# VectorE writes a weight block's low part ahead of two merges, and clears the sum of squares earlier, in a hybrid recurrent trunk

## The chip, the cores and the metric

The kernel runs on one core of a Trainium2 chip. The metric is the device time of one launch in microseconds (us), the median over several launches. Lower is better.

## The reference, cut to what matters

A trunk of two layers works on 544 tokens of width 1024: a prompt of 512 tokens and 8 sequences of 4 tokens, with the same weights. Each layer is a feed-forward block, a mixer of three branches, and a second feed-forward block:

```python
x = x + 0.5 * _swiglu(_rmsnorm(x, p['norm_ffn1']), p['w_ffn1_in'], p['w_ffn1_out'])
xn = _rmsnorm(x, p['norm_mix'])
...                                    # y_ml (mLSTM), y_gla (gated linear attention)
xc, cb1 = _causal_conv(lx, cb0, p['w_conv'], p['b_conv'])
h_lru, h1 = _rglru(xc, ...)            # r, i: two gates, each a product of xc with a 128x128 block
y_lru = h_lru * jax.nn.gelu(ly)
gm = jax.nn.sigmoid(mgate).reshape(B, T, N_BRANCH, D_MODEL)
merged = gm[:, :, 0] * y_ml + gm[:, :, 1] * y_gla + gm[:, :, 2] * y_lru
x = x + merged @ p['w_out']
x = x + 0.5 * _swiglu(_rmsnorm(x, p['norm_ffn2']), p['w_ffn2_in'], p['w_ffn2_out'])
```

The change lies at the seam between the third branch (the LRU) and the product with `w_out`.

## The kernel before, in words

**Products in three passes.** A float32 product is made of a high and a low part of both operands: high times high, high times low, low times high. The high part is a rounded copy that ScalarE (ACT) writes, the low part is the rest, which VectorE (DVE) subtracts. TensorE (PE) can start on a weight block only when both parts lie in SBUF.

**Weight blocks.** The weights come in blocks of 128x2048 floats (1024 KB), numbered through the whole kernel, into two slots, 0 and 1, in turn. SyncE (SP) loads a block into `stage` once the low part of the block two before it is written (`split_done`). ACT writes `wh` (`split_hi`, line 969) when the load has landed and PE has finished with the block that held the slot; it signals `hi_done`. DVE writes `wl` (`split_lo`, line 1449) after `hi_done` and signals `split_done`, for which PE waits ahead of the block. Each block feeds two output tiles, one in the PSUM pair `stream_a`, one in `stream_b`; a tile is 8 K-tiles of 6 matmuls. A tile that is finished must be taken out of PSUM by DVE (`tile_free`) before PE may write that pair again.

**The LRU stage.** A layer has four LRU pairs (`lru_pair`), each with three weight blocks: `lx`, `ly` and the branch gate. All engines' orders are written out by hand and are strict. In `lru_pair` on DVE, `take_x` and `conv` make the convolution, `decayed` and `recur` the recurrence, and `merge(v)` (lines 2182 to 2190) combines the three branches of channel tile v in five instructions: two products, a sum, and the high (`mh`) and the low part (`ml`) of `merged`, signalled by `m_ready`. In the first three pairs of a layer the merges are left over to the next pair. In the last pair both run at its end. `split(b)` inside a pair is `split_lo` of block b of the pair's count: `split(2)` is the branch gate's block, `split(3)` and `split(4)` are the next two blocks to come; at the last pair those are the first and the second block of `w_out`. ACT has the matching order at the end of a pair: the sigmoid of the branch gate for v = 0 and v = 1 (line 1339, each after DVE took the tile), then `split_hi` of the block of `split(4)`.

**The output stage.** Four `w_out` blocks follow, numbered 0 to 3 here. For block 0 PE takes K-tiles 0 to 5 of `stream_a`, then 0 to 5 of `stream_b`, then 6 and 7 of `stream_a`, then 6 and 7 of `stream_b`; K-tile 6 waits for `merge(0)` of the last pair, K-tile 7 for `merge(1)`:

```python
for ks in (range(KT - 2), range(KT - 2, KT)) if j == 0 else (range(KT),):
    for e in range(2):
        tile(t + e, ..., ks=ks, late=lambda left: pe.wait_ge(m_ready, L * KT + (KT - left)))
```

Block 1 begins when both parts of its weights are there and when DVE has added block 0's `stream_a` tile onto `x` (`residual`, line 1469). Between the LRU stage and the first `residual`, DVE clears a small tile to signal `lru_done` (line 2244), for which ACT waits ahead of four stores of states, and clears `acc`, the running sum of squares of the next RMSNorm (`clear_acc`, line 1475). After each `residual` ACT writes the high part and the square of the new `x`, and DVE the low part and the sum. While the attention heads run, `acc` holds another quantity (`bc`); the LRU stage doesn't use it.

**Ahead of the LRU stage** DVE finishes the last attention head (`invert_root`, `merge_head`), signals `heads_done`, clears the first columns of `lxp` (line 2239) and goes into the first pair's convolution, on whose result PE's gate matmuls (line 909) wait. `link` makes the next instruction of the engine wait for the one before; `chain.restart()` resets the count of these waits.

Of the kernel before, what the change touches and what calls it, by code (L numbers as in the profile page):

```python
# [98 lines left out]
class Chain:  # L99
# [22 lines left out]
    def link(self, ins):  # L122
        self.n += 1
        ins.then_inc(self.sem, 1)
        self.eng.wait_ge(self.sem, self.n)
# [5 lines left out]
def trunk(nc, x_T, w_up1, w_down1, w_mix, w_gates, w_o, w_up2, w_down2, vec, b_if, w_lr2, w_ra, w_ri, consts, level_masks,  # L131
          m0, c0, n0, s0, h0, conv0, o_y, o_pc, o_pm, o_ps, o_ph, o_pconv,
          o_sc, o_sn, o_sm, o_ss, o_sh, o_sconv, rows_dram):
    with ExitStack() as ctx:
        def sb(name, shape, dt=F32, where=ctx):
            return where.enter_context(nc.sbuf_tensor(name, shape, dt))
# [17 lines left out]
        acc = sb("acc", [P, N])  # L154
# [179 lines left out]
        def halves(ap):  # L334

            return ap.rearrange("p (a b) -> p a b", a=2)

        def banks(p):
            return p[:, :, 0:HALF]
# [1087 lines left out]
        def _(dve):  # L1427
            chain = Chain(dve, dve_chain, init_done)
            link = chain.link
# [3 lines left out]
            def tile_ready(t):  # L1433
                dve.wait_ge(tile_done, t + 3)

            def take(t, slot, dst, scale=None, out=None):

                tile_ready(t)
                if scale is None:
                    ins = tt_(halves(dst), banks(pair[slot] if out is None else out), rs2, ALU.mult)  # L1440
                else:
                    ins = stt(halves(dst), banks(pair[slot]), scale, rs2, ALU.mult, ALU.mult)
                ins.then_inc(tile_free, 1)
                dve.wait_ge(tile_free, t + 3)

            def split_lo(n, slot, width):

                dve.wait_ge(hi_done, n + 1)
                tt_(wl[:, slot, 0:width], stage[:, slot, 0:width], wh[:, slot, 0:width].bitcast(F32),  # L1449
                    ALU.subtract).then_inc(split_done, 1)  # L1450
# [8 lines left out]
            def prepare(m, g_col, n_sq, parts=True):  # L1459

                if parts:
                    low_part(m, g_col, n_sq)
                dve.wait_ge(sq_ready, n_sq + 1)
                tt_(acc[:], acc[:], sq[:], ALU.add).then_inc(acc_ready, 1)
                dve.wait_ge(acc_ready, n_sq + 1)

            def residual(t, slot, m, scale):
                tile_ready(t)
                stt(halves(x[:, m, :]), banks(pair[slot]), scale, halves(x[:, m, :]),  # L1469
                    ALU.mult, ALU.add).then_inc(tile_free, 1)  # L1470
                dve.wait_ge(tile_free, t + 3)

            def clear_acc():
                chain.restart()
                link(dve.memset(acc[:], 0.0))

            def reciprocal_norm(k):
                dve.wait_ge(sd_ready, k + 1)
                chain.restart()
                link(dve.reciprocal(rstd[:], sd[:]))  # L1480
# [385 lines left out]
            def invert_root(number):  # L1866

                dve.wait_ge(root_done, number + 2)
                link(dve.reciprocal(hsq[:, 1, :], hsq[:, 1, :]))

            def merge_head(i, first, done=None):

                r = spread(hsq[:, 1, :].unsqueeze(1), 1, 2)
                mo_ = merged[:, ds(i * 2, 2), :]
                if first:
                    link(tt_(mo_, Hh[:], r, ALU.mult))
                else:
                    link(tt_(Hh[:], Hh[:], r, ALU.mult))
                    ins = tt_(mo_, mo_, Hh[:], ALU.add)
                    if done is None:  # L1880
                        link(ins)
                    else:
                        ins.then_inc(done, 1)
# [216 lines left out]
            def lru_x(L, i, j2, j):  # L2100

                t = L * LAYER_TILES + i * 12 + (TILE_MIX + GATE_TILES + 2 * HEADS * HEAD_TILES + 6 * j2)
                tile_ready(t + j)
                tt_(lxp[:, j, 3:3 + HALF], pair[j][:, 0, 0:HALF], rstd[:, 0:HALF], ALU.mult)
                tt_(lxp[:, j, 3 + HALF:3 + T], pair[j][:, 1, 0:T - HALF], rstd[:, HALF:T], ALU.mult)
                tt_(lxs[:, j, :, 3:3 + TS],
                    pair[j][:, 1, T - HALF:HALF].rearrange("p (s t) -> p s t", t=TS),
                    rstd[:, T:N].rearrange("p (s t) -> p s t", t=TS), ALU.mult).then_inc(tile_free, 1)
                dve.wait_ge(tile_free, t + (j + 3))

            def lru_pair(L, i, j2, before):
# [5 lines left out]
                def at(j):  # L2117
                    return i * 4 + (2 * j2 + j)
# [48 lines left out]
                def split(b):  # L2167

                    split_lo(n + b, (3 * j2 + b) % 2, 2 * D)
# [12 lines left out]
                def merge(v):  # L2182

                    dve.wait_ge(l_act, pr * 4 + (3 + v))
                    link(tt_(hseq[:, v, :], hseq[:, v, :], lyg[:, v, :], ALU.mult))
                    link(tt_(br[:, v], br[:, v], hseq[:, v, :], ALU.mult))
                    link(tt_(br[:, v], br[:, v], merged[:, at(v), :], ALU.add))
                    link(dve.tensor_copy(mh[:, at(v), :], br[:, v]))
                    tt_(ml[:, at(v), :], br[:, v], mh[:, at(v), :].bitcast(F32), ALU.subtract).then_inc(m_ready, 1)
                    dve.wait_ge(m_ready, pr * 2 + (v + 1))  # L2190
# [8 lines left out]
                recur(1)  # L2199
                take(t + 5, 1, br[:, 1])  # L2200
                if last:
                    merge(0)
                    merge(1)
                else:
                    lru_x(L, i + j2, 1 - j2, 0)
                split(4)
                return merge

            def mix(L):
                dve.memset(t8[:], 0.0).then_inc(tile_free, 1)  # L2210
                dve.wait_ge(tile_free, L * LAYER_TILES + (TILE_MIX + 3))
                tile_ready(L * LAYER_TILES + (TILE_MIX + 1))
                dve.tensor_copy(halves(raw[0:80]), banks(pair[1])[0:80]).then_inc(tile_free, 1)
                dve.wait_ge(tile_free, L * LAYER_TILES + (TILE_MIX + 4))
                chain.restart()
                link(dve.memset(val[:, :, DV:DV + 1], 1.0))
                link(dve.memset(val[:, NC, 0:DV], 0.0))
                link(dve.memset(Kf[:], 0.0))
                link(dve.memset(Qm[:], 0.0))
                reciprocal_norm(L * 3 + 1)  # L2220
                link(dve.reciprocal(rstdT[:], sdT[:]))
                gate_rows(L)
                dve.wait_ge(rows_ready, L + 1)
                mlstm_head(L, 0, first=True)
                chain.hold()
                with dve.Fori(1, HEADS) as i:
                    mlstm_head(L, i)
                gla_head(L, 0, first=True)
                chain.hold()
                with dve.Fori(1, HEADS - 1) as i:  # L2230
                    gla_head(L, i)
                chain.hold()
                gla_head(L, HEADS - 1, last=True)
                chain.restart()
                lru_x(L, 0, 0, 0)
                invert_root(L * (2 * HEADS) + (2 * HEADS - 1))
                merge_head(HEADS - 1, False, heads_done)
                dve.wait_ge(heads_done, L + 1)
                link(dve.memset(lxp[:, :, 0:3], 0.0))
                merge = None  # L2240
                for i in range(KT // 4):
                    for j2 in range(2):
                        merge = lru_pair(L, i, j2, merge)
                dve.memset(t8[:], 0.0).then_inc(lru_done, 1)
                dve.wait_ge(lru_done, L + 2)
                clear_acc()
                with dve.Fori(0, OUT_BLOCKS // 2) as i:
                    chain.restart()
                    for j in range(2):
                        for e in range(2):  # L2250
                            m = i * 4 + (2 * j + e)
                            residual(L * LAYER_TILES + TILE_OUT + m, e, m, 1.0)
                            prepare(m, L * V_COLS + V_FFN2 + m, L * (3 * KT) + 2 * KT + m)
                        split_lo(L * LAYER_BLOCKS + i * 2 + (BLK_OUT + 2 + j), j, 2 * D)

                dve.wait_ge(state_stored, L * (16 * STORES) + 16 * STORES)
# [133 lines left out]
```

## Time and profile before

| | |
|---|---|
| median of 3 runs | 3016.58 us (3016.06 to 3016.85) |
| profiled execution, its own time | 3016.17 us |
| its span | 3014.0 us |
| PE busy | 2953.7 us, 98% |
| DVE busy | 2272.4 us, 75% |
| ACT busy | 1340.8 us, 44% |
| DMA | 292.73 MB, mean 97 GB/s |
| mean granted TensorE clock | 0.997 of full speed |

Busy time counts instructions that work on data; waiting on a semaphore isn't busy. The span is the time from the first to the last instruction of the profiled execution, and the 2.2 us that its own time has beyond the span lie around it. PE and PEld (its weight loads) overlap.

### The profile page before, as it was taken

How to read it: one execution, taken by the hardware profiler on the slowest of the kernel's cores; microseconds unless marked ns; L12 is line 12 of the kernel's file. 1: busy time of each engine (PE TensorE's matmuls, PEld its weight loads, DVE VectorE, ACT ScalarE, POOL GpSimd, SP SyncE). 2: the span in 40 equal slices, each digit the busy share in tenths (PEclk: the TensorE clock that was granted, in tenths of full speed). 3: DMA queues.
4: the chain of work that ended last, by engine and by line, in shares of the span. 5: the costliest groups of instructions: out<-in, count | busy, mean ns of one | idle time of the engine just before them, and what ended most of it. 6: DMA issues, size and time to landing. Idle time of an engine off the chain costs nothing.

```text
span 3014.0 us, 59955 instructions
## 1 busy us (share of the span) xinstructions
PE 2953.7 (98%) x24960; PEld 2904.6 (96%) x24960; DVE 2272.4 (75%) x3371; ACT 1340.8 (44%) x1733; POOL 12.9 (0%) x36
## 2 busy tenths in 40 slices
PE   8999999999999999999999999999999999999998
PEld 8999999999999999999999999999999999999997
DVE  8685777778788878585785857776878888695766
ACT  5463533334335655363553635333334466453543
POOL 1000000000000000000000000000000000000000
PEclk9999999999999999999999999999999999999999
DMA  3222332323222222232322323233222222222322
GB/s 131 104 98 91 98 109 97 131 96 112 99 89 94 80 83 85 94 103 84 104 78 98 106 97 98 95 127 122 94 93 96 94 91 91 86 78 91 112 84 72
DMA packets 60151, 292.73 MB, mean 97 GB/s; under 512 B 9385, under 2 KB 12265, under 8 KB 32073
## 3 DMA queue, kind: packets, MB, share of 16 engines
q1 hardware_dynamic: 45344, 241.43, 23.7%
q10 hardware_dynamic: 13984, 48.48, 4.4%
q8 instruction: 115, 1.88, 0.2%
q0 software_dynamic: 656, 0.52, 0.1%
q14 instruction: 52, 0.42, 0.0%
HBM read 268.90 MB, written 21.50 MB: 96 GB/s over the span
## 4 chain that ended last, share of the span: by engine, by line
PE 85%; DVE 9%; ACT 3%; issue 1%; DMA 1%; DVEq 0%; ACTq 0%; POOL 0%; POOLq 0%
PE stream_b L477 23%; PE stream_a L477 23%; PE mix L546 11%; PE stream_b L546 6%; PE stream_a L546 5%; PE stream_a L624 5%; PE mix L477 3%; DVE wl L1449 1%; PE mix L909 1%; PE stream_b L630 1%; PE mix L745 1%; PE mix L685 1%; DVE wl L1528 1%; PE mix L829 1%; PE mix L666 1%
## 5 line engine op out<-in xcount | busy, mean ns | idle before, releaser
L1449 DVE TENSOR_TENSOR wl<-stage,wh 128x2048 fp32r<-128x2048 f32 (+1 forms) x148 | 332.7, 2248 | 91.2 <-ACT wh L969 67.0
L969 ACT ACTIVATE wh<-stage 128x2048 fp32r<-128x2048 f32 (+1 forms) x134 | 252.1, 1882 | 318.6 <-PE stream_b L477 221.7
L477 PE MATMUL stream_a<-xh,wh 128*128 128x272 f32 x1280 | 271.0, 293 | 15.6 <-DVE xl L1455 13.2
L477 PE MATMUL stream_b<-xh,wh 128*128 128x272 f32 x1280 | 276.1, 297 | 0.0
L477 PE MATMUL stream_a<-xl,wh 128*128 128x272 f32 x1280 | 265.5, 289 | 0.0
L477 PE MATMUL stream_a<-xh,wl 128*128 128x272 f32 x1280 | 264.9, 288 | 0.0
L477 PE MATMUL stream_b<-xl,wh 128*128 128x272 f32 x1280 | 264.9, 288 | 0.0
L477 PE MATMUL stream_b<-xh,wl 128*128 128x272 f32 x1280 | 264.2, 288 | 0.0
L477 PEld LDWEIGHTS stream_a<-xh,wh 128*128 128x128 f32 x1280 | 202.6, 189 | 18.6 <-DVE wl L1449 13.1
L477 PEld LDWEIGHTS stream_b<-xh,wh 128*128 128x128 f32 x1280 | 201.8, 188 | 7.3 <-issue 3.3
L477 PEld LDWEIGHTS stream_a<-xh,wl 128*128 128x128 f32 x1280 | 201.9, 189 | 0.0
L477 PEld LDWEIGHTS stream_b<-xh,wl 128*128 128x128 f32 x1280 | 201.0, 188 | 0.0
L477 PEld LDWEIGHTS stream_a<-xl,wh 128*128 128x128 f32 x1280 | 200.8, 190 | 0.0
L477 PEld LDWEIGHTS stream_b<-xl,wh 128*128 128x128 f32 x1280 | 200.2, 189 | 0.0
L1028 ACT ACTIVATE wh<-wsum 128x512 fp32r<-128x512 f32 x144 | 90.6, 629 | 212.8 <-DVE wsum L1510 144.8
L1469 DVE SCALAR_TENSOR_TENSOR x<-stream_b,x 128x544 f32<-128x544 f32 (+1 forms) x56 | 40.6, 725 | 178.1 <-PE stream_b L477 176.5
L546 PE MATMUL mix<-th,wh 128*128 128x272 f32 x576 | 167.0, 290 | 3.1 <-ACT sg L1057 3.1
L546 PE MATMUL mix<-tl,wh 128*128 128x272 f32 x576 | 167.0, 290 | 0.0
L546 PE MATMUL mix<-th,wl 128*128 128x272 f32 x576 | 165.7, 288 | 0.0
L1028 ACT ACTIVATE wh<-stage 128x512 fp32r<-128x512 f32 x216 | 133.9, 625 | 39.2 <-PE stream_a L546 18.7
L477 PE MATMUL stream_a<-hh,wh 128*128 128x272 f32 x704 | 146.0, 289 | 0.0
L477 PE MATMUL stream_b<-hh,wh 128*128 128x272 f32 x704 | 146.0, 289 | 0.0
(435 smaller groups left out, 8598.1 us busy)
## 6 DMA issues: line engine op xcount, KB each, us to landing
stage<-in_w_mix SPq DMA_DIRECT2D x88, 1024.0 KB, 4.9
stage<-in_w_up SPq DMA_DIRECT2D x87, 1024.0 KB, 4.9
stage<-in_w_down SPq DMA_DIRECT2D x16, 1024.0 KB, 5.0
stage<-in_w_down SPq DMA_DIRECT2D x32, 512.0 KB, 4.5
stage<-in_w_down SPq DMA_DIRECT2D x16, 768.0 KB, 4.4
CS<-in_c ACTq DMA_DIRECT2D x8, 1024.0 KB, 4.8
out_o_sc<-CS ACTq DMA_DIRECT2D x8, 1024.0 KB
CS<-in_s ACTq DMA_DIRECT2D x8, 1024.0 KB, 4.9
```

The lines of the kernel that those rows point to most:

```text
L477: mm = [pe.matmul(out(h), a(h), b(h), start=f, stop=z) for h in range(2)]
L546: mm = pe.matmul(bank, w[:, q, k, :], moving[x_](k), start=f, stop=z, skip_group_check=onto)
L624: mm = pe.matmul(out, a[:, k, tok], b[:, j, k * DV:(k + 1) * DV], start=f, stop=z)
L630: mm = pe.matmul(pair[1][:, 0, 0:DV], both[:, k * 2 * NS:k * 2 * NS + P], b[:, j, k * DV:(k + 1) * DV], start=f, stop=z)
L666: mm = pe.matmul(Q[g * NS:(g + 1) * NS, b_, 0:DV], Qm[:, s_ * NS:(s_ + 1) * NS], CS[:, s_, :], start=s_ < 4, stop=s_ >= 4)
L685: mm = pe.matmul(Q[:, b_ + h, 0:HALF], ones[:], src[:, h * HALF:(h + 1) * HALF], start=True, stop=True)
L745: mm = pe.matmul(Q[:, v, sl], here, wS[:, sl], start=True, stop=c == 0)
L829: mm = pe.matmul(Q[g * G:(g + 1) * G, 1 + r // 4, o:o + G], lhs[:, k0:k0 + G], rhs[:, k0:k0 + G], start=True, stop=True)
L969: act.activation(wh[:, slot, 0:width], stage[:, slot, 0:width], ACT.Copy).then_inc(hi_done, 1)
L1028: act.activation(wqh[:, q], src, ACT.Copy).then_inc(done, 1)
L1449: tt_(wl[:, slot, 0:width], stage[:, slot, 0:width], wh[:, slot, 0:width].bitcast(F32), ALU.subtract).then_inc(split_done, 1)
L1469: stt(halves(x[:, m, :]), banks(pair[slot]), scale, halves(x[:, m, :]), ALU.mult, ALU.add).then_inc(tile_free, 1)
```

## The change: two steps of VectorE's order are moved

```diff
@@ lru_pair
                 take(t + 5, 1, br[:, 1])
                 if last:
+                    split(4)
                     merge(0)
                     merge(1)
                 else:
                     lru_x(L, i + j2, 1 - j2, 0)
-                split(4)
+                    split(4)
                 return merge
@@ mix
                 link(dve.memset(lxp[:, :, 0:3], 0.0))
+                link(dve.memset(acc[:], 0.0))
                 merge = None
...
                 dve.memset(t8[:], 0.0).then_inc(lru_done, 1)
                 dve.wait_ge(lru_done, L + 2)
-                clear_acc()
                 with dve.Fori(0, OUT_BLOCKS // 2) as i:
                     chain.restart()
```

In the last pair of a layer `split(4)` stands ahead of the two merges instead of behind them; the other pairs keep their order. The clearing of `acc` moves from the end of the LRU stage to its start, and one `chain.restart()` that `clear_acc` held goes. Nothing else differs, on any engine.

## Rows read from the trace of the kernel before

**Rows 1.** PE's waits, whole span: us in total, times, longest.
```profile
PE stream_a L477 <- DVE x L1469: 3.8, 2, 1.9
...
PE stream_a L477 <- DVE ml L2189: 1.9, 2, 0.9
```

**Rows 2.** PE in time, layer 1's seam: start, us, instruction, idle before.
```profile
1091.77 0.41 PE L477 MATMUL stream_a<-mh,wh 128*128 128x272 f32 x2
...
1093.62 0.53 PE L477 MATMUL stream_a<-mh,wh 128*128 128x272 f32 x2 [0.94 <-DVE ml L2189]
...
1094.24 0.41 PE L477 MATMUL stream_a<-ml,wh 128*128 128x272 f32 x2
...
1095.74 0.41 PE L477 MATMUL stream_b<-ml,wh 128*128 128x272 f32 x2
1098.05 0.52 PE L477 MATMUL stream_a<-mh,wh 128*128 128x272 f32 x2 [1.91 <-DVE x L1469]
```

**Rows 3.** DVE in time, layer 1's seam.
```profile
1086.56 0.72 DVE L2185 TENSOR_TENSOR hseq<-hseq,lyg 128x544 f32<-128x544 f32 x1 [0.20 <-ACT br L1339]
...
1090.08 0.72 DVE L2185 TENSOR_TENSOR hseq<-hseq,lyg 128x544 f32<-128x544 f32 x1
...
1092.84 0.72 DVE L2189 TENSOR_TENSOR ml<-br,mh 128x544 fp32r<-128x544 f32 x1
1093.60 2.29 DVE L1449 TENSOR_TENSOR wl<-stage,wh 128x2048 fp32r<-128x2048 f32 x1
1095.84 0.07 DVE L2244 MEMSET t<- 128x8 f32 x1
1096.27 0.51 DVE L1475 MEMSET acc<- 128x544 f32 x1 [0.36 <-DVE t L2244]
1097.27 0.72 DVE L1469 SCALAR_TENSOR_TENSOR x<-stream_a,x 128x544 f32 x1 [0.49 <-DVE acc L1475]
```

**Rows 4.** ACT in time, both seams: the high part of `w_out` block 1.
```profile
1086.96 1.90 ACT L969 ACTIVATE wh<-stage 128x2048 fp32r<-128x2048 f32 x1
...
2576.50 1.90 ACT L969 ACTIVATE wh<-stage 128x2048 fp32r<-128x2048 f32 x1
```

**Rows 5.** DVE in time: a low part that waits for its high part.
```profile
1105.09 2.29 DVE L1449 TENSOR_TENSOR wl<-stage,wh 128x2048 fp32r<-128x2048 f32 x1 [0.79 <-ACT wh L969]
```

**Rows 6.** ACT in time: that high part.
```profile
1103.15 1.90 ACT L969 ACTIVATE wh<-stage 128x2048 fp32r<-128x2048 f32 x1
```

**Rows 7.** PE and DVE in time, layer 2: a tile's end and its `residual`.
```profile
2600.98 0.41 PE L477 MATMUL stream_b<-ml,wh 128*128 128x272 f32 x2
...
2601.56 0.72 DVE L1469 SCALAR_TENSOR_TENSOR x<-stream_b,x 128x544 f32 x1 [1.36 <-PE stream_b L477]
```

**Rows 8.** PE in time, layer 2's seam.
```profile
2583.15 0.52 PE L477 MATMUL stream_a<-mh,wh 128*128 128x272 f32 x2 [0.92 <-DVE ml L2189]
...
2587.58 0.52 PE L477 MATMUL stream_a<-mh,wh 128*128 128x272 f32 x2 [1.92 <-DVE x L1469]
```

**Rows 9.** PE and DVE in time, starts of both LRU stages.
```profile
941.17 0.25 DVE L2136 SCALAR_TENSOR_TENSOR xc<-lxs,vectors,xc 128x32 f32<-128x32 f32 x1
...
941.47 1.19 PE L909 MATMUL mix<-xc,wra 128*128 128x272 f32 x4 [1.12 <-DVE xc L2136]
...
2430.49 0.25 DVE L2136 SCALAR_TENSOR_TENSOR xc<-lxs,vectors,xc 128x32 f32<-128x32 f32 x1
...
2431.28 1.16 PE L909 MATMUL mix<-xc,wra 128*128 128x272 f32 x4 [1.61 <-DMA wri<-in_w_ri]
```

**Rows 10.** Windows: length, busy us (instructions) of PE, PEld, DVE, ACT, POOL, then granted clock, DMA share, GB/s.
```profile
1096.00:1100.00 4.00, 2.09 (x17) 1.95 (x16) 1.93 (x3) 1.30 (x2) 0.00 (x0) 1.00 0.76 235
2588.00:2592.00 4.00, 4.00 (x22) 4.00 (x22) 2.15 (x3) 1.71 (x3) 0.00 (x0) 0.57 0.65 241
```

**Rows 11.** PE in time: block 1's first `stream_b` matmuls, layers 1 and 2.
```profile
1104.17 0.41 PE L477 MATMUL stream_b<-mh,wh 128*128 128x272 f32 x2
...
2595.22 0.41 PE L477 MATMUL stream_b<-mh,wh 128*128 128x272 f32 x2
```

## The prediction

> **What bounds the kernel now.** The page of the profile has PE busy for 98% of the span and the chain that ended last is 85% PE. So the first question is where PE stands still, and the second what ends each stall. The list of PE's waits is the first view: in it the reader finds two waits for an `ml` of line 2189 (1.9 us together) and two for an `x` of line 1469 (3.8 us), one of each per layer [rows 1]. These are the two stalls at the seam between LRU and output stage, the place of the change. The second view is PE in order of time there. In layer 1 PE begins K-tile 6 of `stream_a` at 1091.77 without a stall, waits 0.94 us ahead of K-tile 7 (from 1092.68 to 1093.62) until the last merge is written, does the rest of block 0, and waits 1.91 us until 1098.05 ahead of block 1 [rows 2]. The third view is DVE in the same stretch: `take` has ended 0.20 us ahead of 1086.56, then the two merges (3.52 us each from start to start), the low part of block 1 (2.24 us to the next start), the `lru_done` tile, the clearing of `acc`, and only then `residual` at 1097.27 [rows 3]. PE's first stall is for the merges, its second for what stands between the merges and `residual`. The fourth view is ACT: the high part of block 1, without which its low part can't be written, runs from 1086.96 to 1088.86 [rows 4]. Layer 2 has the same picture: stalls of 0.92 and 1.92 us [rows 8].
>
> **The change part by part.** I work with layer 1's times and give layer 2 where it differs. No instruction is added or removed but a restart of the chain of links; all is a matter of order.
>
> *The low part goes ahead of the merges.* DVE reaches it at 1086.36 and finds the high part not done. It is strictly in order, so everything behind the wait stands: both merges, for which PE waits, then `lru_done` and `residual`. A low part that waits for its high part starts 0.04 us after it ends (1105.09 against 1103.15 + 1.90 = 1105.05) [rows 5, 6]. So it starts at 1088.86 + 0.04 = 1088.90 instead of 1093.60, an idle time of 2.5 us. The merges follow 2.24 us later: `merge(0)` from 1091.14 instead of 1086.56, which is 4.58 us late [rows 3]. Layer 2's high part ends at 2576.50 + 1.90 = 2578.40 [rows 4].
>
> What PE does: K-tile 6, ready at 1091.77, now waits for `merge(0)`. That ends at 1091.14 + 3.48 = 1094.62 (the second merge started at 1090.08, 3.52 after the first, and its last instruction takes 0.72 from 1092.84 on, so a merge ends 3.48 after its start), so a stall of some 2.8 us appears where there was none. K-tile 7 then starts at 1093.62 + 4.58 = 1098.20, after a stall of again some 2.7 us [rows 2, 3].
>
> From K-tile 7 to the last matmul of block 0 PE needs 1095.74 + 0.25 - 1093.62 = 2.37 us (rows of two matmuls start 0.25 apart), so block 1 could start at 1098.20 + 2.37 = 1100.57 [rows 2]. Does it have to wait for `residual`? K-tile 7 of `stream_a` ends at 1098.20 + (1094.24 + 0.41 - 1093.62) = 1099.23 [rows 2]; `residual` starts 0.17 us after a tile's end (2601.56 against 2600.98 + 0.41) [rows 7] and takes 0.72, and PE starts 0.06 after it (1098.05 against 1097.27 + 0.72): 1100.18. DVE itself is free in time: its last merge ends at 1098.14, and from the `lru_done` tile to `residual` went 1.43 us with the clearing of 0.51 inside [rows 3], so without it some 0.92, which is 1099.1. The second stall is gone, with 0.4 us to spare. Block 1 starts at 1100.57 instead of 1098.05: **2.5 us later in each layer** (the 4.58 of late merges less the 2.06 of the vanished stall, 1098.05 less 1095.99). In layer 2 the same terms give 2578.44 + 2.24 + 7.00 + 0.06 = 2587.74 for K-tile 7 against 2583.15, 4.59, and the old stall 2587.58 - 2583.15 - 2.37 = 2.06 [rows 8], again 2.5.
>
> Is this lateness given back? In what is left of the output stage the waiting is DVE's: it waits 1.36 us for a finished tile before a `residual` [rows 7]. A stage in which PE is never waiting passes a delay on in full. SP's load of the block after next into the slot is issued some 4.7 us earlier, behind nothing that PE waits for, so I cost it at nothing; ACT issues its four stores some 2.4 us later, in the time in which it waits for `residual` anyway, and they too cost nothing; without this cover it would be their two us of issuing.
>
> *The clearing of `acc`.* Where it leaves, the gain is inside the stall just counted. Where it goes, it stands between the first columns of `lxp` and the convolution for which PE's gate products wait. Layer 1: the last instruction of the convolution starts at 941.17 and PE 0.30 later, after 1.12 us of waiting for it [rows 9]; 0.51 us of clearing [rows 3] and some 0.04 for the link come in full: **+0.55**. Layer 2: PE waited for a transfer until 2431.28; the convolution's last instruction moves from 2430.49 to 2431.04 and PE to 2431.34: **+0.06**, as the transfer hides the rest [rows 9]. Without that cover it would be 0.55 too.
>
> *TensorE's clock.* In layer 2 the granted clock between 2588 and 2592 had a mean of 0.57, so 0.43 / 0.5 x 4 = 3.4 us were at 1.2 GHz, right after the two stalls; in layer 1 the same two stalls were followed by 2.4 GHz throughout (1.00) [rows 10]. What it cost: the first tile of block 1 took 2595.22 - 2587.58 = 7.64 us in layer 2 and 1104.17 - 1098.05 = 6.12 in layer 1 [rows 2, 8, 11], so 1.52. In the changed kernel PE stands still for some 5.5 of 6.4 us ahead of K-tile 7. No row shows such a pair of stalls in the middle of the kernel. The ends: no slow stretch at all (1.52 less than before), or two stretches of that length at each seam (3 x 1.52 = 4.6 more). I take the value nearest to the layer 2 row: one such stretch at each seam, two where one was, **+1.5**. That the stalls are longer than the ones after which the clock fell speaks for it at both seams.
>
> The Trainium skill, TensorE: Matmul & The Clock Gate, section Terms, puts the loss at the throttled time times (1 - K/N), half of it at 1.2 GHz. By that the 3.4 us would cost 1.7, an estimate after that page, and the sum would come out some 0.2 us higher. The measured tile says 1.52, and I keep it.
>
> **The sum.** 0.55 + 0.06 + 2 x 2.5 + 1.5 = 7.1 us. On the profiled execution's own 3016.17 us that is **3023.3 us**. The median of the runs shown is 0.41 above that execution and the runs lie 0.79 apart, about half the cost of one slow stretch, so I don't correct for it.
>
> **The rivals.**
>
> *A: the overtaking is nearly free.* If the high part were there when DVE comes to the low part, the merges would be late by 2.24 only. K-tile 7 would start at 1095.86, block 1 at 1098.23 against 1098.05: +0.18 per layer, with the clearing 1.0 in all, **3017.1 us**, not slower. It decides at one point: whether ACT ends the high part by 1086.36. Against it: ACT ends it at 1088.86, because it is queued behind the sigmoid of the tile that DVE takes just before [rows 3, 4]. For it: DVE's wait may hide something that the profile doesn't show me.
>
> *B: the clock doesn't follow the stalls.* Layer 1 kept 2.4 GHz after 0.94 and 1.91 us of stalls [rows 2, 10]. If the changed kernel has as many slow stretches as before, the cost is 5.6 and the time **3021.8**; with none at all, 3020.3. Against it: the stalls are each longer, and separated by one K-tile only.
>
> *C: the removed stall is pure gain.* If the merges weren't what PE waits for, the second stall would go (2 x 2.06) and the slow stretch with it (1.52), less the clearing (0.61): 5.0 us, **3011.1**. It needs PE to reach K-tile 7 after 1098.20; it reaches it at 1092.68 [rows 2]. Almost excluded.
>
> **How the numbers follow.** A measurement of this kernel can tell 0.2%, 6.03 us, from no change; the bound for slower is 3022.6. The forecast has 0.74, with its own range of 3022.0 to 3025.8 (up to some 1.6 more stretches of slow clock than I count, or a little less than one); about 0.63 of it lies above the bound and 0.11 below. B has 0.13, A 0.09, both within the bound, C 0.04. So slower 0.63, same 0.33, faster 0.04. The range goes from 3020.0, which takes in both forms of B, to 3025.8; A and C stay out, 0.13, and a little at the top.
>
> **What would show it.** In the changed kernel's trace: DVE idle some 2.5 us ahead of the low part in each layer, released by ACT's `wh`; PE with two stalls of 2.7 to 2.8 us, both released by DVE's `ml`, ahead of K-tiles 6 and 7, and none for line 1469 ahead of block 1; the span from the start of the high part of `w_out` block 1 on ACT to block 1's first matmul 2.5 us longer (11.09 before); granted clock at 0.5 for some 3 us after both seams; the first convolution of layer 1 0.55 us later against the `lxp` clearing, with PE's wait there 1.7 instead of 1.1. The prediction is wrong in its mechanism if DVE doesn't idle ahead of the low part, wrong in size if the clock stays at 2.4 GHz or if the output stage gives time back.

## The result, and the profile after

The changed kernel's median is 3024.61 us over 9 runs (3023.23 to 3026.78), and 3016.85 (3016.06 to 3018.33) for the kernel before over the same rounds: a ratio of 1.0027, with a 95% interval of 1.0018 to 1.0035. That is 7.8 us between the medians and 8.1 by the ratio. The median lies above the prediction's bound for slower, 3022.6; the interval's lower end, 1.0018, lies just under the 0.2% from which that bound was made. The profiled execution took 3024.06 us, with a span of 3022.2, against 3016.17 and 3014.0. PE is busy for 2958.1 us instead of 2953.7, for the same 24960 matmuls.

The list of PE's waits, after (us in total, times, longest). It answers to [rows 1]; the two waits for line 1469 ahead of `stream_a` are gone, and those for the merges are four instead of two:

```profile
PE stream_a L477 <- DVE ml L2189: 9.1, 4, 2.8
...
PE mix L909 <- DVE xc L2136: 3.6, 2, 1.8
```

DVE in order of time at layer 1's seam, after. It answers to [rows 3]:

```profile
1086.17 0.72 DVE L1440 TENSOR_TENSOR br<-stream_b,rstd 128x544 f32<-128x544 f32 x1
1089.50 2.29 DVE L1449 TENSOR_TENSOR wl<-stage,wh 128x2048 fp32r<-128x2048 f32 x1 [2.60 <-ACT wh L969]
1091.71 0.72 DVE L2185 TENSOR_TENSOR hseq<-hseq,lyg 128x544 f32<-128x544 f32 x1
...
1097.97 0.73 DVE L2189 TENSOR_TENSOR ml<-br,mh 128x544 fp32r<-128x544 f32 x1
...
1100.63 0.72 DVE L1469 SCALAR_TENSOR_TENSOR x<-stream_a,x 128x544 f32 x1 [1.80 <-PE stream_a L477]
```

The reader is to see the 2.60 us in which DVE has two merges ready to run and stands behind the low part, because ACT's high part ends at 1089.40. Layer 2 has the same wait, 2.60 us until 2584.52.

```profile
1087.50 1.90 ACT L969 ACTIVATE wh<-stage 128x2048 fp32r<-128x2048 f32 x1
```

PE in the same stretch, after, for [rows 2]. K-tile 6 now waits as well, and from K-tile 7 to block 1 there is no stall, but rows of two matmuls are 0.45 us apart instead of 0.25 until 1101.64:

```profile
1095.24 0.82 PE L477 MATMUL stream_a<-mh,wh 128*128 128x272 f32 x2 [2.76 <-DVE ml L2189]
...
1098.75 0.82 PE L477 MATMUL stream_a<-mh,wh 128*128 128x272 f32 x2 [1.79 <-DVE ml L2189]
1099.37 0.66 PE L477 MATMUL stream_a<-mh,wl 128*128 128x272 f32 x2
...
1102.45 0.41 PE L477 MATMUL stream_a<-mh,wh 128*128 128x272 f32 x2
```

The windows, after, for [rows 10] (the granted clock is the third number from the end): 1.2 GHz at layer 1's seam, at layer 2's, and in a third place, right after the start of layer 2's LRU stage. A fourth, at 763 to 767, is told below. The last row is the whole of layer 1's seam: a mean of 0.72 over 12 us is some 6.8 us at 1.2 GHz, twice the 3.4 us of the kernel before, and they begin before K-tile 6 (the window 1095 to 1101 has 0.50 throughout). Layer 2's seam has the same mean over 2587 to 2599.

```profile
1096.00:1100.00 4.00, 2.21 (x10) 1.89 (x9) 2.66 (x5) 0.00 (x0) 0.00 (x0) 0.50 0.07 22
2436.00:2440.00 4.00, 4.00 (x15) 3.30 (x14) 3.90 (x8) 1.08 (x3) 0.00 (x0) 0.57 0.00 0
2592.00:2596.00 4.00, 2.23 (x10) 2.23 (x11) 2.06 (x5) 0.00 (x0) 0.00 (x0) 0.50 0.08 12
...
1092.00:1104.00 12.00, 7.45 (x41) 6.92 (x41) 8.60 (x14) 1.30 (x2) 0.00 (x0) 0.72 0.31 101
```

The starts of both LRU stages, after, for [rows 9]. DVE's first clearing stood 4.15 us ahead of PE's gate products in layer 1 and 4.64 in layer 2 before; it is 4.84 in both now. Layer 2's stall is released by DVE and no longer by the transfer:

```profile
942.03 1.18 PE L909 MATMUL mix<-xc,wra 128*128 128x272 f32 x4 [1.80 <-DVE xc L2136]
...
2435.63 1.49 PE L909 MATMUL mix<-xc,wra 128*128 128x272 f32 x4 [1.81 <-DVE xc L2136]
```

```profile
937.19 0.06 DVE L2240 MEMSET lxp<- 128x6 f32 x1
937.43 0.51 DVE L2241 MEMSET acc<- 128x544 f32 x1 [0.18 <-DVE lxp L2240]
```

**Where the 8.2 us of the span came from.** I laid the two profiled executions side by side by the starts of the same instructions:

| stretch | later by, us |
|---|---|
| start to 628 us | -0.9 |
| 628 to 774, a stretch at 1.2 GHz at 763 to 767 that wasn't there before | +0.9 |
| 774 to layer 1's block 0 (1082.77 to 1083.31), with the first clearing | +0.6 |
| layer 1's seam, block 0 to block 2 | +3.8 |
| to layer 2's block 0 (2572.31 to 2578.34), with the clearing (0.2) and the stretch at 1.2 GHz at 2436 | +1.7 |
| layer 2's seam | +2.2 |
| the rest | -0.1 |

The stretch at 763 follows a stall of PE in an attention head that no semaphore ends, 1.4 us before and 1.9 after. The first moved instruction runs at 937, so neither can come from the change directly; of the profiles below, those of the changed kernel, of its repetition and of "high part sooner" have this stretch, the others don't.

The seam is measured from PE's first matmul of `w_out` block 0 to its first of block 2, four tiles. Two tiles without a stall took 12.03 us in the changed kernel (1102.45 to 1114.48), so four would take some 24.06, an estimate. The table gives it for all kernels of this study, with the stalls ahead of K-tile 6, K-tile 7 and block 1 and whether the profile has 1.2 GHz there. The kernels are told below.

| kernel | seam 1 | seam 2 | stalls | 1.2 GHz | median, us |
|---|---|---|---|---|---|
| before | 27.41 | 28.93 | 0, 0.9, 1.9 | 2 only | 3016.2 to 3016.9 |
| changed | 31.17 | 31.16 | 2.8, 1.8, 0 | both | 3024.61 |
| changed, again | 31.10 | 32.57 | 2.8, 1.8, 0 | both | 3025.55 |
| low part only | 32.32 | 31.35 | 2.8, 1.8 to 2.5, 0 | both | 3023.79 |
| clearing only | 26.54 | 26.56 | 0, 0.9, 1.05 | none | 3015.14 |
| high part sooner | 27.28 | 28.80 | 0.2, 2.5, 0 | 2 only | 3016.84 |
| clearing hidden | 26.55 | 26.54 | 0, 0.9, 1.05 | none | 3012.65 |
| clearing and tile hidden | 25.94 | 25.90 | 0, 0.9, 0.45 | none | 3011.17 |
| changed, filled | 29.84 | 29.80 | 0.25, 0, 0 | none | 3023.65 |
| changed, loop written out | 31.18 | 31.94 | 2.8, 1.8 to 2.5, 0 | both | 3025.02 |
| before, filled | 27.47 | 27.47 | 0, 0.2, 0.25 | none | 3016.73 |
| before, loop written out | 27.44 | 29.00 | 0, 0.9, 2.0 | 2 only | 3015.61 |

Each kernel but the one before had 6 to 11 runs, and each a profile of one execution; the seams are those of the profile, the medians those of the runs. The kernel before, measured beside the experiments, had medians of 3016.20 (beside "low part only", "clearing only", "clearing and tile hidden" and "changed, filled") and 3016.44 (beside the others, on two chips).

### The profile page after: what moved, and what is told of

Its sections match the earlier page's. It is cut to its first block, busy times and chain, and to the rows that moved or that the text cites. A ratio compares the mean times of both kernels' runs of the same rounds, so it can differ in the third digit from the quotient of the medians.

```text
span 3022.2 us, 59949 instructions
## 1 busy us (share of the span) xinstructions
PE 2958.1 (98%) x24960; PEld 2908.4 (96%) x24960; DVE 2272.3 (75%) x3371; ACT 1340.8 (44%) x1733; POOL 12.9 (0%) x36
## 4 chain that ended last, share of the span: by engine, by line
PE 86%; DVE 9%; ACT 3%; issue 1%; DMA 1%; DVEq 0%; ACTq 0%; POOL 0%; POOLq 0%
PE stream_b L477 24%; PE stream_a L477 23%; PE mix L546 11%; PE stream_b L546 6%; PE stream_a L624 5%; PE stream_a L546 5%; PE mix L477 3%; DVE wl L1449 1%; PE mix L909 1%; PE stream_b L630 1%; PE mix L745 1%; PE mix L685 1%; ACT wh L969 1%; PE mix L829 1%; DVE wl L1528 1%
```

## The experiments

**The low part alone.** The changed kernel without the clearing's move:

```diff
                 link(dve.memset(lxp[:, :, 0:3], 0.0))
-                link(dve.memset(acc[:], 0.0))
...
                 dve.wait_ge(lru_done, L + 2)
+                clear_acc()
```

> Only the low part goes ahead of the two merges; acc is cleared where it was before. My theory, by the terms of the prediction: the merges come 4.6 us late and the second stall (2.06 us) goes, 2.5 us per seam, and the clock at 1.2 GHz costs some 1.5 us more than before: +6.5 us, 3023.3. The rival is that the clearing at the start of the LRU stage, which costs some 0.6 us by its own length in each layer, costs 2 to 3 us in all, since it makes PE's stall there longer and the clock falls after it (a stretch at 1.2 GHz stood there in layer 2 of the changed kernel): then this kernel is at +5, 3021.8, and the clearing alone at +1.5 or more.

Measured: 3023.79 against 3016.20, ratio 1.0023 (1.0014 to 1.0033). The low part's place carries nearly all of the loss. My theory had 3023.3 and the rival 3021.8; the median is nearer to mine, but the interval, 3020.4 to 3026.2 in us, takes in both, and it is too wide to give the clearing a share by subtraction. With `acc` cleared behind the merges PE's list still has no wait for line 1469 ahead of `stream_a`, so the second stall goes by the low part's move alone.

**The clearing alone.** The other half of the change:

```diff
                 link(dve.memset(lxp[:, :, 0:3], 0.0))
+                link(dve.memset(acc[:], 0.0))
...
                 dve.wait_ge(lru_done, L + 2)
-                clear_acc()
```

> Only the clearing of acc moves to the start of the LRU stage; the low part stays behind the merges. By the trace it takes 0.5 to 0.9 us out of each seam's second stall, since DVE comes to residual sooner, and puts 0.6 us into layer 1's first convolution and 0.1 to 0.2 into layer 2's, where a transfer hides the rest. My theory: about -0.6 us, 3016.2, no change that can be measured. The rival (the lengthened stall at the LRU stage's start trips the clock) gives +1 or more, 3018, with a stretch at 1.2 GHz near 942 or 2434.

Measured: 3015.14 against 3016.20, ratio 0.9995 (0.9986 to 1.0004): no change that can be told, as expected. PE's wait ahead of block 1 in this kernel:

```profile
1099.03 0.52 PE L477 MATMUL stream_a<-mh,wh 128*128 128x272 f32 x2 [1.05 <-DVE x L1469]
```

1.05 instead of 1.91 us at both seams, so -0.9 each, against +0.7 and +0.2 at the LRU starts. The rival's time, 3018, didn't come, but half of it holds: this profile does have a stretch at 1.2 GHz at 942 to 946, after the stall of 1.80 us there. The two seams are 3.2 us shorter in this profile, 1.5 of it for want of a slow stretch, which outweighs it.

**The clearing and the tile hidden.** The order of the kernel before, with `acc` cleared where DVE waits for PE in the first pair, and the `lru_done` tile ahead of the last two merges:

```diff
                 recur(0)
+                if i == 0 and j2 == 0:
+                    link(dve.memset(acc[:], 0.0))
                 take(t + 4, 0, br[:, 0])
...
                 if last:
+                    dve.memset(t8[:], 0.0).then_inc(lru_done, 1)
+                    dve.wait_ge(lru_done, L + 2)
                     merge(0)
...
-                dve.memset(t8[:], 0.0).then_inc(lru_done, 1)
-                dve.wait_ge(lru_done, L + 2)
-                clear_acc()
```

> The order of the kernel before, with acc cleared in the first LRU pair, right ahead of a take for which DVE waited 2.7 us for PE, and with the lru_done tile ahead of the last two merges. Nothing is added to any wait of PE at the start of the LRU stage. My theory: the second stall shrinks from 2.06 by 0.5 to 1.0 us per seam: -1.0 to -2.0 us, 3015 to 3016, and one slow stretch of the clock less in some runs. The rival is that the low part itself is what the seam has to be rid of, so that moving the rest around brings nothing: 3016.9.

Measured: 3011.17 against 3016.20, ratio 0.9983 (0.9974 to 0.9992). This kernel beats both. My theory had the sign and a third of the size. DVE and PE of this kernel at layer 1's seam:

```profile
1087.10 0.07 DVE L2204 MEMSET t<- 128x8 f32 x1
1087.22 0.72 DVE L2185 TENSOR_TENSOR hseq<-hseq,lyg 128x544 f32<-128x544 f32 x1
...
1094.25 2.29 DVE L1449 TENSOR_TENSOR wl<-stage,wh 128x2048 fp32r<-128x2048 f32 x1
1096.46 0.72 DVE L1469 SCALAR_TENSOR_TENSOR x<-stream_a,x 128x544 f32 x1
```

```profile
1094.27 0.52 PE L477 MATMUL stream_a<-mh,wh 128*128 128x272 f32 x2 [0.93 <-DVE ml L2189]
1097.23 0.52 PE L477 MATMUL stream_a<-mh,wh 128*128 128x272 f32 x2 [0.45 <-DVE x L1469]
```

`residual` starts before the low part has ended. The 1.43 us that stood between the two in the kernel before [rows 3] held 0.58 us of clearing; the rest was waiting for its own last instruction, resetting a semaphore and entering the loop (DVE is idle for 0.36 and 0.49 us behind the two clearings), and all of it is gone once nothing is waited for right ahead of the loop: -1.47 us per seam, 2.9 together. The seams are 1.47 and 3.03 us shorter, 4.5 in all, and 1.56 of this is the slow clock of layer 2.

**The changed kernel with its stalls filled.** Written out, the loop lets the filling stand at block 0 alone:

```diff
+            def keep_busy(count):
+                for _ in range(count):
+                    pe.matmul(Q[:, 3, 0:HALF], wh[:, 0, 0:P], mh[:, 0, 0:HALF], start=True, stop=True)
+            def late_fill(L, left, e, j, i):
+                if e == 0 and j == 0 and i == 0:
+                    keep_busy((20, 20)[1 - left])
+                pe.wait_ge(m_ready, L * KT + (KT - left))
...
-                with pe.Fori(0, OUT_BLOCKS // 2) as i:
+                for i in range(OUT_BLOCKS // 2):
...
-                                     late=lambda left: pe.wait_ge(m_ready, L * KT + (KT - left)))
+                                     late=lambda left: late_fill(L, left, e, j, i))
```

> The changed kernel, with 20 matmuls of 128x272 (some 2.5 us at full clock) into an unused PSUM bank ahead of K-tile 6 and 20 ahead of K-tile 7 of the first w_out block, in PE's two stalls, so that PE is busy while it waits for the merges (PE's loop over the w_out blocks is written out for it). The results of these matmuls are not used. My theory says that of the changed kernel's 7.8 us some 2.6 are matmuls at 1.2 GHz after the seams: with full clock after them 3022.0, and 1.00 in the windows after both seams. The rival, that the clock costs nothing there and the whole loss is DVE's order, gives 3024.6; if the filling lasts longer than the stalls it is slower than that.

Measured: 3023.65, ratio 1.0025 (1.0015 to 1.0034). The rival had 3024.6 and my theory 3022.0; the median is nearer to the rival's, and the interval takes in both. The profile says otherwise: PE at layer 1's seam in this kernel, with no stall left that matters and full clock:

```profile
1092.71 2.69 PE L922 MATMUL mix<-mh,wh 128*128 128x272 f32 x20
1095.65 0.52 PE L477 MATMUL stream_a<-mh,wh 128*128 128x272 f32 x2 [0.25 <-DVE ml L2199]
...
1099.17 0.52 PE L477 MATMUL stream_a<-mh,wh 128*128 128x272 f32 x2
...
1101.53 0.41 PE L477 MATMUL stream_a<-mh,wh 128*128 128x272 f32 x2
```

From K-tile 7 to block 1 it takes 2.36 us, the prediction's sum had 2.37, instead of the 3.70 of the changed kernel (1098.75 to 1102.45). Both seams are 1.3 us shorter than the changed kernel's. So the seams gained what my theory said, and the gain went elsewhere; three later runs (the kernel before filled, and the two loops written out) look for where.

**The high part sooner.** The changed kernel, with ACT's order at the last pair turned round too:

```diff
                 gelu(1)
+                if i * 2 + j2 == KT // 2 - 1:
+                    split(4)
                 branch(0)
                 branch(1)
-                split(4)
+                if i * 2 + j2 < KT // 2 - 1:
+                    split(4)
```

> The changed kernel, and in the last LRU pair ACT writes the high part of w_out block 1 ahead of the two branch sigmoids instead of behind them, so that it is done when DVE comes to the low part. My theory, that DVE's wait of 2.6 us for the high part is what makes the overtaking dear: the low part then starts at 1086.4, the first merge at some 1088.7 (the branch sigmoid ends just before), K-tile 7 at 1095.7 and block 1 at 1098.1 in the times of the kernel before, against 1098.05. Seams +0.1 us each, clearing +0.7, clock 0 to +1.5 (one stall of 2.8 us instead of 0.9 and 1.9): 3017 to 3018.5 on a kernel before of 3016.2, some 6 us under the changed kernel. The rival, that the merges are late because 2.24 us of low part stands ahead of them and the wait matters little, leaves it within 2 us of the changed kernel's 3024.6.

Measured: 3016.84 against 3016.44, ratio 1.0003 (0.9994 to 1.0012), 8.7 us under the changed kernel on the same chip (3025.55). This is rival A's condition made real, and its price of 3017.1 lies well inside the interval. The profiled executions are 7.8 us apart: 6.2 at the seams (31.17 to 27.28 and 31.16 to 28.80, 1.3 of it the slow clock of layer 1's), and 1.5 for the stretch at 2436, which this profile doesn't have. ACT and DVE of this kernel:

```profile
1085.26 1.90 ACT L969 ACTIVATE wh<-stage 128x2048 fp32r<-128x2048 f32 x1
```

```profile
1086.51 0.72 DVE L1443 TENSOR_TENSOR br<-stream_b,rstd 128x544 f32<-128x544 f32 x1
1087.27 2.29 DVE L1452 TENSOR_TENSOR wl<-stage,wh 128x2048 fp32r<-128x2048 f32 x1
1089.48 0.72 DVE L2188 TENSOR_TENSOR hseq<-hseq,lyg 128x544 f32<-128x544 f32 x1
```

The high part ends at 1087.16, DVE comes at 1087.23 and doesn't wait. Block 0's last part and block 1 follow with the same total of stalls as before, one of 2.5 us in the place of two.

**The kernel before with its stalls filled.** The same `keep_busy`, with 6 matmuls ahead of K-tile 7 and 14 ahead of block 1, reading `mh` alone:

```diff
+                    pe.matmul(Q[:, 3, 0:HALF], mh[:, 1, 0:P], mh[:, 0, 0:HALF], start=True, stop=True)
...
...
+                    keep_busy((0, 6)[1 - left])
...
+                        if j == 1 and i == 0:
+                            keep_busy(14)
                         block_ready(n)
```

> The kernel before, with 6 matmuls of 128x272 (0.75 us) into an unused bank ahead of K-tile 7 and 14 (1.75 us) ahead of w_out block 1, inside PE's two stalls at each seam, the loop over the w_out blocks written out; their results are not used. If stretches at 1.2 GHz cost the kernel before 0 to 1.5 us per seam from run to run, this takes them away: block 1's first tile at 6.1 us in both layers and a median 1 to 1.5 us lower, 3015. If the clock isn't tied to the stalls there is no difference: 3016.2. Filling that outlasts a stall shows as less than 0.3 us of wait for line 1469 and a gain that is smaller.

Measured: 3016.73, ratio 1.0001 (0.9992 to 1.0010): no gain. The seams are at 27.47 in both layers, so layer 2's slow stretch is gone (28.93 before), and still the time is no better. Its list of waits has:

```profile
PE mix L829 <- issue: 3.6, 3, 1.5
```

The kernel before has 1.4 us, once. These are stalls of PE in the gated-linear-attention heads which no semaphore ends.

**The clearing hidden, without the tile.**

```diff
                 recur(0)
+                if i == 0 and j2 == 0:
+                    link(dve.memset(acc[:], 0.0))
                 take(t + 4, 0, br[:, 0])
...
-                clear_acc()
```

> The kernel before with one thing moved: acc is cleared in the first LRU pair ahead of a take for which DVE waited 2.7 us for PE. The kernel that also put the lru_done tile ahead of the last two merges came out at 3011.2, 5 us under the kernel before, where I had expected 1 to 2. Theory: the second stall goes from 1.9 to 1.05 us in both layers by the clearing alone (-1.7 us) and to 0.45 with the tile too (-3.0), and the rest of the 5 is the slow clock that no longer follows the shorter stalls. Then this kernel is at 3016.2 - 1.7 = 3014.5, and down to 3013 if the clock stays up at 1.05 us. The rival, that the clearing explains nearly all of it, gives 3011.5.

Measured: 3012.65 against 3016.44, ratio 0.9986 (0.9977 to 0.9996). That is just under the low end of my theory (3013 to 3014.5) and 1.15 us over the rival's 3011.5; the interval doesn't separate them. DVE's wait in which the clearing now lies is shorter by it and PE doesn't notice:

```profile
955.30 0.51 DVE L2197 MEMSET acc<- 128x544 f32 x1 [0.18 <-DVE sh L2162]
957.78 0.72 DVE L1440 TENSOR_TENSOR br<-stream_a,rstd 128x544 f32<-128x544 f32 x1 [1.96 <-PE stream_a L477]
```

Against the clearing at the start of the LRU stage (3015.14, on another chip) the place is worth 2.5 us between the medians, of which the traces show 0.9 as added length. This profile has a stretch at 1.2 GHz too, at 2431 to 2434, behind a stall of 1.8 us that a transfer ends. The tile's further move brings 0.6 us at each seam by the profile.

**The changed kernel again,** unaltered.

> The changed kernel once more, unaltered, on this chip, as the base for the others: 3024.6 was its median, 3023 to 3027 its range. By my theory its spread is made of stretches at 1.2 GHz of some 1.5 us each, at places that differ from run to run (after the stalls at the start of the LRU stage and at other stalls), and both seams always have one. So its profile shows two such stretches at the seams again, and 0 to 3 elsewhere. The rival, that their place is fixed by the kernel, has the same stretches as the first profile: near 763 and 2436 too.

Measured: 3025.55 against 3016.44, ratio 1.0030 (1.0018 to 1.0041). Its profile has 1.2 GHz at both seams, and at 764 and 2436 as the first one had. So the rival holds for these two executions, and my theory of changing places doesn't; but the changed kernel with its loop written out, below, has a third stretch at 942 and none at these two. What fixes the place stays open.

**The loops written out, without filling.** Two controls, one for each filled kernel:

```diff
-                with pe.Fori(0, OUT_BLOCKS // 2) as i:
+                for i in range(OUT_BLOCKS // 2):
```

> The kernel before with PE's loop over the w_out blocks written out, and nothing else: the control for the filled kernels. The filled kernel before had no slow clock at the seams and yet came out at 3016.7, no faster; its trace has 1.7 us more of stalls in the attention heads that no semaphore ends (line 829, issue: 3.6 us three times against 1.4 to 2.0). My theory: writing the loop out moves PE's later code and brings these stalls, so this kernel is at 3016.4 + 1.7 = 3018.1 with the same 3.6 us of issue stalls, and filling is worth 1.4 us against it. The rival, that filling is worth nothing since the clock is not tied to the stalls, has this kernel at 3016.7 like the filled one.

> The changed kernel with PE's loop over the w_out blocks written out, and nothing else: the control for the filled changed kernel (3023.65). My theory, that the clock's share of the changed kernel's loss is 1.3 us at each seam (block 1 starts 3.7 us after K-tile 7, and 2.36 with filling), puts it at 3023.65 + 2.7 = 3026.3, with two stretches at 1.2 GHz at the seams. The rival, no share of the clock, gives 3023.7.

Measured: 3015.61 against 3016.44 for the kernel before (ratio 0.9997, 0.9988 to 1.0006) and 3025.02 for the changed one (1.0029, 1.0017 to 1.0041). My theory of the first fell: the loop isn't what brings the issue stalls. Its list has:

```profile
PE mix L829 <- issue: 1.5, 1, 1.5
```

The 20 or 40 added matmuls per layer are the only difference left: both filled profiles have three such stalls of 3.5 and 3.6 us in all, the ten others one or two of 1.4 to 2.0. Why they appear stays open. Laid against this control, the filled kernel before is 1.5 us shorter at layer 2's seam, and loses 2.5 us between 2057 and 2397, in layer 2's attention heads, of which 2.1 are two issue stalls at 2188 and 2387; the filled changed kernel likewise gains 1.3 and 2.1 us at its seams and loses 2.5 there. Against its control it is 1.4 us faster by the medians, on another chip, and 2.7 was expected; the interval of the control takes in both my 3026.3 and the rival's 3023.7. The filled kernel before is 1.1 us slower than its control by the medians, again on another chip. That the clock is worth 1.3 to 2.1 us at each seam of the changed kernel is shown by the seams; that this much comes off the whole time when the clock is kept up was not shown, as no filling without the issue stalls was tried.

## Why the prediction was right

The forecast was +7.1 us, 3023.3, in a range of 3020.0 to 3025.8; 3024.6 was measured. By its steps:

- *DVE idles ahead of the low part*: 2.5 us forecast, 2.60 measured, released by ACT's `wh`, in both layers. Taking this wait away, with DVE's new order kept, takes away 8.7 us by the medians. This is the cause, shown.
- *The merges 4.58 us late, block 1 2.5 us late, the second stall gone*: less the 0.54 us that the whole seam lies later, K-tile 7 started 4.59 us later than before (1093.62 to 1098.75). With full clock (the filled kernel) the seam is 29.84 and 29.80 against an undisturbed 27.41: 2.4 per seam.
- *Not given back*: right; in layer 1 block 1 came 4.40 us later than before and block 2 4.30. In layer 2 it was 9.90 and 8.26, and the difference is mostly the cost of the slow stretch that the kernel before had there between the two.
- *One slow stretch per seam*: right in place, with luck in its price. The forecast took the stretch of the kernel before, 3.4 us behind both stalls, at 1.52 us. What came was 6.8 us at 1.2 GHz, from before K-tile 6 on, with PE standing still for 2.1 us of it in layer 1. At the changed seams, 8 of 8 in four profiles had 1.2 GHz; of the seams with 0.9 and 1.9 to 2.0 us of stalls 2 of 4, of those with 0.9 and at most 1.05 none of 6. In the profiled execution the stretch cost layer 1 1.34 us (31.17 - 29.84) and at three seams of other profiles with the low part ahead 2.1 to 2.8; over all eight it is 1.8 on average (against 29.82), so 1.5 was fair and a little low. Since it fell ahead of block 1 and not behind, the stretch from ACT's high part to block 1's first matmul grew by 3.9 us (11.09 to 14.95) where the forecast's sign said 2.5, and "0.5 for some 3 us" was 6.8. The wait of the second stall was shown as 1.8 where I had 2.7, because K-tile 6 itself ran at 1.2 GHz in between; its end was as forecast.
- *The clearing, +0.55 and +0.06*: measured +0.69 and +0.20. I had taken 0.04 us for the link, from instructions that follow at once; this one waited 0.18 for the clearing ahead of it. What I missed is that the stall at the LRU start may be followed by 1.2 GHz too: with the clearing there, 4 of 12 such stalls were, without it 1 of 12. By length, 5 of the 13 of 1.80 to 1.82 us were, and none of the 11 of 1.1 to 1.7. These are few cases, and one profile per kernel; that the clearing raises the chance is likely and not shown. In layer 2 of the profiled execution the stretch cost some 1.5 us.
- *The sum* came out close in part by luck. In the profiled executions the seams gave 6.0 us (3.8 and 2.2) where it had 6.5, the clearing 0.9 where it had 0.6, and the stretch at 2436 the 1.5 that it didn't have.
- *Rival A* was rightly priced and rightly rejected: its condition, ACT done by the time DVE comes, was made true in one experiment and gave its number. *Rival B* (3021.8 with no more slow stretches) and *C* fell.

By the Trainium skill, TensorE: Matmul & The Clock Gate, section Terms, a slow stretch of 3.4 us costs 1.7 us, an estimate. The measured tiles don't quite agree: the kernel before lost 1.52, and with the loop written out the same tile took 7.62 us in layer 2 (2588.15 to 2595.77) against 6.07 in layer 1, which is 1.55. The tile's own rows stay the better price.

## What to carry to other kernels

On an engine that runs strictly in order, compare two times before moving a step ahead: when its operand is ready on the other engine, and when this engine would arrive. Here the difference of 2.6 us, and the 2.2 us of the step itself, were paid by the steps behind, for which the critical engine waited; only the 2.1 us of the stall that vanished came back. The same seam had 1.5 us per layer to give by moving out what needs no order at all: a clearing into a wait, and a signal ahead of the merges, so that nothing waits for itself ahead of a loop.

## What the runs showed of the hardware that I had not expected

- A clearing, a wait for it, a reset semaphore and a loop's entry took 1.43 us between two instructions of VectorE, 0.58 of them work. Without a wait in front ("clearing and tile hidden", 1096.46 against 1094.25 + 2.29), the next instruction started 0.08 us before the last one's end.
- In both kernels with extra matmuls at the seams, PE had 2 us more of issue stalls in layer 2's attention heads, 200 to 400 us ahead of the seam (3.6 us in three against 1.5 in one). These heads took 2.5 us longer, against 1.5 and 3.5 us gained at the seams.
- Stalls of 1.8 to 2.5 us are followed by 1.2 GHz in some executions and layers and not in others. At the seams here such a stretch cost 1.3 to 2.8 us, as much as the smaller edits, such as the clearing's move, are worth.
